# Layer 0 retrieval: the two tokens left over by groups of four share one full gather for two steps

## What was changed

In layer 0 each step now has 15 full gathers for 60 tokens. The rows of the two tokens left over go into one gather of 128 rows for two steps (4 heads), issued as the sixteenth gather of every odd step: partitions 0 to 63 hold the rows of the even step, 64 to 127 those of the odd one. So layer 0 has 62 gathers of 128 rows in place of 60 of 128 and 4 of 64; the number of rows is the same. To serve both halves, slots 62 and 63 of the window hold copies of tokens 60 and 61 (`x_win`, and `ident_twice` in the turn of `w_out`), ScalarE copies the indices and gates of column 15 apart from the others (`by_column`), and GpSimd spreads the gates of that column with a mask of its own. The buffers of `h_three` and `rest` follow from the new count.

```diff
--- before.py
+++ after.py
@@ -72,7 +72,9 @@
 PICKS = [SIDE * s for s in SLOTS]
 PER_GATHER = P // (TOPK * SIDE)
 GROUPS = 16
-GATHERS = [-(-n // PER_GATHER) for n in TOKENS]
+FULL = [n // PER_GATHER for n in TOKENS]
+PAIRED = TOKENS[0] % PER_GATHER
+PAIR_AT = TOKENS[0] - PAIRED
 AHEAD = [1, 2]
 SETS = P // TOPK
 STACK = 32
@@ -121,9 +123,14 @@
     return [SIDE * step + g for g in range(SIDE)]
 
 
+def last_two(layer, step):
+
+    return layer == 0 and step % 2 == 1
+
+
 def begun(layer, step):
 
-    return layer * STEPS * GATHERS[0] + step * GATHERS[layer]
+    return layer * (STEPS * FULL[0] + STEPS // 2) + step * FULL[layer] + (step // 2 if layer == 0 else 0)
 
 
 
...
@@ -264,8 +272,8 @@
         conv_n = part(KC, OWN)
         conv_h = part(KC, OWN)
         y_tok = part(BLOCK)
-        h_three = shaped(uv[H_AT][:, 0:2 * KC * PARTS * STACK], (2, KC, PARTS * STACK))
-        rest = [uv[REST_AT][0:PARTS * STACK, i * D:(i + 1) * D] for i in range(2)]
+        h_three = [shaped(uv[(begun(layer, 0) + H_AT) % UV][:, 0:2 * KC * PARTS * STACK], (2, KC, PARTS * STACK)) for layer in range(2)]
+        rest = [[uv[(begun(layer, 0) + REST_AT) % UV][0:PARTS * STACK, i * D:(i + 1) * D] for i in range(2)] for layer in range(2)]
 
 
         part = carve(scratch, 2832)
@@ -324,12 +332,9 @@
                 n += 1
             return n
 
-        def gather_rows(layer, q):
-            return TOPK * SIDE * (min(TOKENS[layer], PER_GATHER * (q + 1)) - PER_GATHER * q)
-
         def gathers(layer, step):
 
-            return [(begun(layer, step) + q, q) for q in range(GATHERS[layer])]
+            return [(begun(layer, step) + q, q) for q in range(FULL[layer] + last_two(layer, step))]
 
         def block_end(name, b):
 
@@ -424,13 +429,18 @@
             pool.wait_ge(S("pool_step"), 1)
             pool.affine_select(out=ident[:, :], in_=ident[:, :], compare_op=ALU.not_equal, fill=1.0, base=0,
                                pattern=[[-1, P]], channel_multiplier=1).then_inc(S("c_ident"), 1)
+            pool.wait_ge(S("c_ident"), 1)
+            of, to = (v.rearrange("p (t k) -> p t k", k=SLOT) for v in (ident, ident_twice))
+            pool.tensor_copy(to[:, :, 0:WIN], of[:, :, 0:WIN])
+            pool.tensor_copy(to[:, :, WIN:SLOT], of[:, :, PAIR_AT:WIN]).then_inc(S("c_ident"), 1)
             for k in range(HALF):
                 f = pool.memset(freq[:, k:k + 1], float(np.float32(THETA) ** (-np.float32(k) / np.float32(HALF))))
             f.then_inc(S("c_freq"), 1)
 
             for c in X_CUTS[:-1]:
                 pool.wait_ge(S(f"in_x{c}"), 16)
-            pool.tensor_copy(x_win[:, :, :], x_all[:, :, 0:SLOT]).then_inc(S("x_kept"), 1)
+            pool.tensor_copy(x_win[:, :, 0:WIN], x_all[:, :, 0:WIN])
+            pool.tensor_copy(x_win[:, :, WIN:SLOT], x_all[:, :, PAIR_AT:WIN]).then_inc(S("x_kept"), 1)
             pool.iota(iota16[:, :], pattern=[[1, TOPK]], base=0, channel_multiplier=0,
                       allow_small_or_imprecise_dtypes=True)
             for a in range(TOPK):
@@ -478,9 +488,8 @@
                         if step == 0 and m == REST_AT:
 
                             pool.wait_ge(S(f"part{PARTS - 1}"), 2 + layer)
-                        r = gather_rows(layer, q)
-                        pool.indirect_dma_start(uv[n % UV][0:r, :], None, t[f"uv{layer}"],
-                                                bass.IndirectOffsetOnAxis(ap=idx[0:r, sg, q:q + 1], axis=0)
+                        pool.indirect_dma_start(uv[n % UV][:, :], None, t[f"uv{layer}"],
+                                                bass.IndirectOffsetOnAxis(ap=idx[:, sg, q:q + 1], axis=0)
                                                 ).then_inc(S(f"uv_landed{n % UV}"), 16)
                         if m == (2 if step else REST_AT - 1):
 
@@ -488,10 +497,15 @@
                             if sg >= 2:
                                 before = sg - 1
                                 pool.wait_ge(S("wv_ready"), begun(before // STEPS, before % STEPS))
-                            pool.tensor_tensor(gate_w[:, sg % 2, :].rearrange("p (q k) -> p q k", k=COLS),
-                                               gate_t[:, sg, :].unsqueeze(2).broadcast_to([P, GROUPS, COLS]),
-                                               tok_mask[layer].unsqueeze(1).broadcast_to([P, GROUPS, COLS]),
-                                               ALU.mult).then_inc(S("gate_spread"), 1)
+                            n_full = FULL[layer]
+                            f = pool.tensor_tensor(gate_w[:, sg % 2, 0:n_full * COLS].rearrange("p (q k) -> p q k", k=COLS),
+                                                   gate_t[:, sg, 0:n_full].unsqueeze(2).broadcast_to([P, n_full, COLS]),
+                                                   tok_mask[0].unsqueeze(1).broadcast_to([P, n_full, COLS]), ALU.mult)
+                            if last_two(layer, step):
+
+                                f = pool.tensor_tensor(gate_w[:, sg % 2, n_full * COLS:], gate_t[:, sg, n_full:].broadcast_to([P, COLS]),
+                                                       tok_mask[1], ALU.mult)
+                            f.then_inc(S("gate_spread"), 1)
 
 
         def slab_ready(pe, n):
@@ -545,7 +559,11 @@
                 pe.wait_ge(S("block_taken"), blk - 1)
             for c in range(BLOCKS[name][3] // P):
                 cols = slice(c * P, (c + 1) * P)
-                a = pe.transpose(bank[6 + blk % 2][:, cols], block_out[:, blk % 2, cols], ident[:, :])
+                if name == "w_out":
+
+                    a = pe.matmul(bank[6 + blk % 2][:, cols], block_out[:, blk % 2, cols], ident_twice[:, :], start=True, stop=True)
+                else:
+                    a = pe.transpose(bank[6 + blk % 2][:, cols], block_out[:, blk % 2, cols], ident[:, :])
             a.then_inc(S("turned"), 1)
 
         def pe_peer(pe, layer):
...
@@ -841,6 +859,7 @@
 
             pe.wait_ge(S("gm_done"), 2)
             multiply(pe, "w_out", 0, cat, range(4, KC))
+            pe.wait_ge(S("c_ident"), 2)
             turn(pe, "w_out", 0)
             pe_peer(pe, 0)
 
@@ -918,15 +937,24 @@
                 act.wait_ge(S("gate_shift"), STEPS * layer + step + 1)
                 act.activation(gate_e[picked], shift[picked], ACT.Exp, accum_out=gate_sum[picked, 0:1]).then_inc(S("gate_exp"), 1)
 
+            def by_column(to, of, step, ready):
+
+                sg, n = STEPS * layer + step, FULL[layer]
+                if layer == 0:
+                    half = slice(0, P // 2) if step % 2 == 0 else slice(P // 2, P)
+                    both = sg + 1 - step % 2
+                    act.activation(to[half, both, n:n + 1], of[half, n:n + 1], ACT.Copy)
+                act.activation(to[:, sg, 0:n], of[:, 0:n], ACT.Copy).then_inc(ready, 1)
+
             def indices(step):
                 sg = STEPS * layer + step
                 act.wait_ge(S("idx_by_expert"), sg + 1)
-                act.activation(idx[:, sg, :], bank[3][:, 0:GROUPS], ACT.Copy).then_inc(S("idx_ready"), 1)
+                by_column(idx, bank[3][:, 0:GROUPS], step, S("idx_ready"))
 
             def gates(step):
                 sg = STEPS * layer + step
                 act.wait_ge(S("gate_by_expert"), sg + 1)
-                act.activation(gate_t[:, sg, :], bank[3][:, GROUPS:2 * GROUPS], ACT.Copy).then_inc(S("gate_ready"), 1)
+                by_column(gate_t, bank[3][:, GROUPS:2 * GROUPS], step, S("gate_ready"))
 
             def split(i, n):
 
...
@@ -1587,16 +1615,16 @@
         c["halo"] = _np.where(gate_slot, 0.0, NEG)[:, None]
         part = _np.arange(P)
         pair = _np.arange(SETS)
-        masks, sels, toks = [], [], []
+        masks, sels = [], []
         for layer in range(2):
             slots, side, per = SLOTS[layer], SIDE, PER_GATHER
             slot, group = part % slots, part // slots
             masks.append(((slot % per)[:, None] == pair // side) & (group[:, None] == pair % side))
             sels.append((slot // per)[:, None] == _np.arange(GROUPS))
-            toks.append((part // (TOPK * side))[:, None] == _np.where(_np.arange(COLS) < per, _np.arange(COLS), -1))
         c["set_mask"] = _np.concatenate(masks, axis=1).astype(f32)
         c["group_sel"] = _np.concatenate(sels, axis=1).astype(f32)
-        c["tok_mask"] = _np.concatenate(toks, axis=1).astype(f32)
+        each = part[:, None] // (TOPK * SIDE)
+        c["tok_mask"] = _np.concatenate([each == _np.arange(COLS), each % PAIRED == _np.arange(COLS)], axis=1).astype(f32)
         c["v_gain"] = a["gm_v_gain"][0].reshape(4, P).T
         rope = _np.concatenate([a["mla_q_gain"][0, NOPE:], a["mla_k_gain"][0, NOPE:]])
         c["rope_gain"] = _np.broadcast_to(rope, (P, 2 * ROPE))
```

More of the change, by code:

```diff
@@ L158, in build @@
         ident = sb("ident", [P, P])
+        ident_twice = sb("ident_twice", [P, P])
         ones = sb("ones", [P, P])
@@ L564, in stacks @@
                     for c in range(KC):
```

(10 more changed lines are left out.)

## What the kernel has to compute

```python
def peer_layer(h, w_q, sub_keys, expert_u, expert_v):
    ...
    def retrieve(xb):
        q = (xb @ w_q).reshape(T, PEER_HEADS, 2, PEER_HALF)
        s = jnp.einsum('thcd,chnd->thcn', q, sub_keys, ...)
        top_s, top_i = lax.top_k(s, PEER_TOPK)
        ...
        best_s, best_pos = lax.top_k(cand_s..., PEER_TOPK)
        idx = ...                                  # 16 experts for each token and head
        gate = jax.nn.softmax(best_s, axis=-1)
        act = jax.nn.gelu(jnp.einsum('thkd,td->thk', expert_u[idx], xb))
        return jnp.einsum('thk,thkd->td', gate * act, expert_v[idx])
```

## The kernel as it stood

| what | value |
|---|---|
| median of 3 runs | 469.02 us (468.58 to 472.72) |
| profiled execution, its own time | 473.99 us |
| span of the profiled core (core 1, the slowest) | 472.2 us |
| spans of the 8 cores | 459.6 to 472.2 us |
| busy shares PE / DVE / ACT / POOL | 77% / 53% / 30% / 25% |
| DMA queue of the gathers (software) | 98.57 MB, 64.5% of the 16 DMA engines' span |
| read from HBM | 145.44 MB, 308 GB/s over the span |
| chain that ended last, largest line | DMA sb_arena<-uv,sb_idx, 45% |

### Its profile

How to read it: one execution, slowest core, us unless ns; L and a number is a source line. 1 busy time by engine, 2 the same in 40 slices (tenths; PEclk the granted TensorE clock), 3 DMA queues, 4 the chain that set the end, 5 groups by cost and what they waited for, 6 DMA issues and landing times.

```text
span 472.2 us, 5864 instructions; the slowest of 8 cores (459.6 to 472.2 us)
## 1 busy us (share of the span) xinstructions
PE 364.5 (77%) x2051; PEld 132.7 (28%) x2051; DVE 252.4 (53%) x699; ACT 141.6 (30%) x383; POOL 116.0 (25%) x180
## 2 busy tenths in 40 slices
PE   6999798688796789767777786789967667676665
PEld 4433454443121112111111111258746311111100
DVE  1734642834944675347643433348548887663443
ACT  2154442652421141111411111153544424141111
POOL 2201000160333332323322321006502443323300
PEclk9999988868867655667675757789985775555555
DMA  7999999989999999999999999689998999999993
GB/s 196 321 328 329 333 325 322 313 238 319 337 326 285 322 325 330 276 325 339 330 334 282 314 341 334 158 242 305 347 335 309 318 328 346 339 342 337 340 329 165
DMA packets 27598, 145.96 MB, mean 309 GB/s; under 512 B 3248, under 2 KB 3632, under 8 KB 15408
## 3 DMA queue, kind: packets, MB, share of 16 engines
q0 software_dynamic: 13600, 98.57, 64.5%
q1 hardware_dynamic: 13824, 47.00, 30.6%
q10 hardware_dynamic: 144, 0.02, 0.0%
HBM read 145.44 MB, written 0.13 MB: 308 GB/s over the span
## 4 chain that ended last, share of the span: by engine, by line
DMA 47%; PE 25%; DVE 11%; issue 9%; ACT 5%; POOL 2%; SPq 0%; DVEq 0%; POOLq 0%; ACTq 0%
DMA sb_arena<-uv,sb_idx 45%; PE wide L525 8%; DVE sb_junk L1254 5%; PE bank L650 5%; DMA sb_ring<-w_in 2%; PE bank L706 2%; PE wide L633 1%; PE bank L708 1%; POOL sb_arena L482 1%; PE bank L723 1%; ACT sb_wv L1001 1%; PE wide L548 1%; PE bank L762 1%; PE wide L762 1%; ACT sb_acts L994 1%
## 5 line engine op out<-in xcount | busy, mean ns | idle before, releaser
L1254 DVE SCALAR_TENSOR_TENSOR sb_junk<-wide,sb_arena 128x1024 bf16<-128x1024 f32 x96 | 117.5, 1224 | 141.7 <-DMA sb_arena<-uv,sb_idx 98.3
L650 PE MATMUL bank<-sb_arena,sb_wv 128*64 128x512 f32 (+1 forms) x512 | 133.6, 743 | 74.6 <-ACT sb_wv L1001 74.1
L482 POOL DMA_INDIRECT sb_arena<-uv,sb_idx x96 | 92.6, 964 | 264.5 <-PE bank L650 179.9
L633 PE MATMUL wide<-sb_stack,sb_sel 96*128 96x512 bf16 x192 | 83.5, 532 | 0.0
L994 ACT ACTIVATE sb_acts<-sb_dots 128x1 f32<-128x1 f32 x96 | 19.6, 204 | 204.9 <-DVE sb_junk L1254 204.9
L650 PEld LDWEIGHTS bank<-sb_arena,sb_wv 128*64 128x64 f32 (+1 forms) x512 | 22.5, 155 | 144.0 <-ACT sb_wv L1001 140.2
L525 PE MATMUL wide<-sb_ring,sb_h_win 128*32 128x128 f32 (+2 forms) x640 | 47.5, 345 | 6.3 <-ACT sb_stack L940 4.7
L633 PEld LDWEIGHTS wide<-sb_stack,sb_sel 96*128 96x128 bf16 x192 | 12.5, 107 | 95.9 <-issue 81.1
L525 PEld LDWEIGHTS wide<-sb_ring,sb_h_win 128*64 128x64 f32 (+1 forms) x640 | 34.1, 146 | 15.5 <-ACT sb_stack L940 5.2
L1001 ACT ACTIVATE sb_wv<-sb_gate_w,sb_acts 128x4 f32<-128x4 f32 x96 | 28.7, 299 | 3.2
L373 POOL TENSOR_TENSOR sb_arena<-sb_arena,sb_consts 128x992 f32<-128x992 f32 x4 | 8.7, 2164 | 36.7 <-DVEq L1506 36.7
(11 more groups left out here) (257 smaller groups left out, 368.0 us busy)
## 6 DMA issues: line engine op xcount, KB each, us to landing
sb_ring<-w_q SPq DMA_DIRECT2D x32, 512.0 KB, 19.8
sb_ring<-pw SPq DMA_DIRECT2D x24, 512.0 KB, 15.9
sb_ring<-w_in SPq DMA_DIRECT2D x8, 512.0 KB, 16.4
sb_ring<-w_out SPq DMA_DIRECT2D x8, 512.0 KB, 19.6
sb_ring<-w_in SPq DMA_DIRECT2D x8, 336.0 KB, 8.8
sb_arena<-uv,sb_idx POOLq DMA_INDIRECT x96, 21.1
sb_ring<-mla_w_uq SPq DMA_DIRECT2D x3, 384.0 KB, 16.6
sb_ring<-mla_w_ukv SPq DMA_DIRECT2D x2, 512.0 KB, 18.3
```

Source lines behind the costliest of these rows:

```text
L482: pool.indirect_dma_start(uv[n % UV][0:r, :], None, t[f"uv{layer}"], bass.IndirectOffsetOnAxis(ap=idx[0:r, sg, q:q + 1], axis=0)).then_inc ...
L633: a = pe.matmul(wide[n % 2][:, cols], sel[:, col * P:(col + 1) * P], stack[which][:, cols], start=True, stop=True)
L650: a = pe.matmul(bank[0][tile * slots:(tile + 1) * slots, 0:width], wv[:, n % WV, at:at + slots], uv[n % UV][:, D + width * tile:D + width ...
L1254: dve.scalar_tensor_tensor(out=junk[:, :], in0=wide[n % 2][:, :], scalar=1.0, in1=uv[n % UV][:, 0:D], op0=ALU.mult, op1=ALU.mult, accum_ou ...
```

## Expected

The gathers' DMA was taken to bound the kernel; inner partial gathers (3.5 to 5.5 us) and the tail (2.5 to 3.5 us), less 0.3 us and a larger last gather, gave about 7 us: 462.0 us, range 456.0 to 468.0.

## Timing with the edit

Faster: a run takes 1.4% less time than it did.

The changed kernel takes 464.74 us (median of 6 runs, 463.64 to 468.79); the kernel before, run beside it, takes 471.64 us (6 runs, 468.58 to 473.45). The ratio is 0.9864, with a 95% interval of 0.9819 to 0.9909, so the change saves 1.4%, or some 6.4 us. Medians here are over all executions, ratios leave out those in which the cores of one die ran slower than the others, and the rows shown of the kernel with filled gathers come from such a slower one. The profiled core of after is core 1 with a span of 462.5 us; the eight spans are 456.0 to 462.5 us.

A forecast was written before the change was run, and what follows sets the result against it.

The forecast's parts named there:

- The DMA bounds layer 0, and the count of rows is not what changes.: Layer 0: gather transfers, 45% of the span, bound the kernel; rows fetched stay the same, so counting bytes says no change.
- Products, value rounds and issues that go away are worth nothing.: Layer 0: two products, two value rounds and two issues go away, but none of them is what ends last.
- The reason given for the slow stretches: Around a 64-row gather in layer 0: rows seemed unevenly spread over the engines, 281 GB/s over 9 us, 1.2 us lost.
- Three inner partial gathers: Layer 0: each of three inner partial gathers gives back 1.2 to 1.8 us, together 3.5 to 5.5 us.
- The end of layer 0, where the last gathers are awaited: Tail of layer 0, DMA 0.36 and 0.11 busy for 4 us while the convolution waits: gives 2.5 to 3.5 us.
- The way to the other side: Rival: stragglers come from engine drift or other cores' traffic; nothing returns, added costs 1 to 2 us, time 470.5 us.
- a last gather twice as large: End of layer 0: counted against the gain, with no price of its own.
- 0.3 us for the extra ScalarE copy ahead of the first gather: Ahead of the first gather's issue: an extra ScalarE copy costs 0.3 us, counted against the gain.

## Review

### Why the prediction was right in its size and wrong in its mechanism

The main cause: while a partial gather (64 rows onto partitions 0 to 63) lands, the DMA moves rows at about half the rate, 170 GB/s over 5 us against 320 at the same time after the change, so such a gather costs as much as one of 128 rows, and the changed kernel has none. With the 64 rows put on every second partition and nothing else changed (the products then read other rows than were fetched, at the same work), the kernel took 463.58 us against 470.95 us (ratio 0.983, interval 0.975 to 0.991), the whole gain of the change (0.9864, 0.9819 to 0.9909); with the changed kernel's shared gather split into two gathers of 64 rows by halves of the partitions it was nearly all lost again (469.26 us, ratio 0.9973), and with the same split by even and odd partitions it stayed (465.43 us, ratio 0.9877).

- **The DMA bounds layer 0, and the count of rows is not what changes.** Right. The rate in 160 to 210 us of core 1 rose from 316 to 336 GB/s at a busy share of 1.00 and 0.99. Filling the partial gathers to 128 rows, 2.1 MB more, did not make the kernel slower (469.98 against 470.95 us), but it was 6.4 us slower than the kernel with 64 rows on every second partition, about what 2.1 MB take at 336 GB/s.
- **Products, value rounds and issues that go away are worth nothing.** Right. The kernel with the rows on every second partition keeps all 64 gathers, products and value rounds of layer 0 and has the whole gain.
- **The reason given for the slow stretches: "as if the 64 rows were spread unevenly over the engines".** Wrong. The trace shows them spread evenly: wherever a DMA engine's packets could be followed through a gather of 64 rows it carried 4 of them (92 stretches, 16 of any other number but the 8 of a full gather). And all 16 engines were busy in the dip (share 0.95 to 1.01) with half the bytes. What was slow was each row: 0.78 us for 8 KB in the dip against 0.39 us at the same time after the change. What sets this is the partitions written, as the two ways to split one gather show, at 469.26 and 465.43 us. The Trainium skill, page "SBUF — State Buffer", section "Door 1: The DMA port swizzle (why `[64,N]` ≈ `[32,N]`)", states a reason: partitions 0 to 63 are reached through 8 of the 16 ports, so "0..63 covers no more ports than 0..31". The runs agree in kind: half the partitions, half the rate (170 GB/s against 320 over 5 us), and all of it back on even partitions, which by that map lie on all 16 ports. That the ports are the cause is the page's; the runs show only that the place of the rows is.
- **Three inner partial gathers (all but the last of layer 0) at 1.2 to 1.8 us.** Right: 1.4, 1.4 and 1.6 us, mean of the eight cores, product by product against the kernel with the rows on even partitions, 4.4 us in all; the first of them scatters from -3.8 to 5.9 us between the cores. It is about what half a gather costs at the full rate (0.52 MB at 336 GB/s is 1.6 us): a partial gather takes the time of a full one.
- **The end of layer 0, where the last gathers are awaited, 2.5 to 3.5 us.** Mis-sized: 1.95 us, mean of the eight cores (0.7 to 2.9 us). It had been read from core 1 alone, the slowest, where the same comparison gives 2.5 us. Core 1 saved 13.4 us in layer 0 (197.0 to 183.6 us), the mean core 6.9 us (189.4 to 182.5 us), and the metric moved by about 6.4 us. So a stretch of the slowest core in one execution did not tell what the cause costs.
- **The way to the other side: the lag between engines is their own drift or other cores' traffic, nothing comes back, 470.5 us.** It did not come. The time from the first to the last landing of one gather grew in layer 0 from 2.1 to 4.7 us in the kernel before, and only from 2.1 to 2.7 us with the 64 rows on every second partition (means of the eight cores, some landings missing in the records).
- **Against the gain: a last gather twice as large.** It was given no price, and none is seen: layer 0 takes 182.5 us with it and 182.7 us with a last gather of 64 rows on every second partition (means of the eight cores).
- **Against the gain: 0.3 us for the extra ScalarE copy ahead of the first gather.** Mis-sized, and of no weight. The copy of 64x1 takes 0.16 us, but the next starts 0.07 us after it:

```profile
94.49 0.16 ACT L946 ACTIVATE sb_idx<-bank 64x1 int32<-64x1 f32 x1 [0.33 <-PE bank L632]
94.56 0.16 ACT L947 ACTIVATE sb_idx<-bank 128x15 int32<-128x15 f32 x1
```

- **The time.** 462.0 us was forecast from a median of 469.02 us, 7 us less; 464.74 us was measured where before took 471.64 us beside it, 6.9 us less by the medians and 6.4 us by the ratio. The gain of 7 us was right within 0.6 us, though its reason was wrong, and that is not all skill: the terms had been read off as lost time in the trace, so they held whatever caused the loss, and the end of layer 0, put too high by about 1 us, is hidden in the scatter of the total. The difference of 2.7 us to the forecast is mostly that the kernel before was itself slower in the later runs than in its first three.

What stays open: of the 6.9 us that the mean core saves in layer 0, its span shows 4.8 us (464.6 to 459.8 us). The first gather of layer 0 was issued 0.6 to 3.4 us later on six cores and 1.6 and 1.7 us earlier on two, and the time from the last product of layer 0 to the last of layer 1 was 1.3 us longer on average (158.3 to 159.6 us). One execution of each kernel does not tell that from scatter: over the six kernels this stretch is 158.3 to 160.8 us, shortest in the kernel before and 160.8 us both in the kernel with filled gathers and in the one with the split by halves. On core 1 the DMA moved 308 GB/s in 370 to 390 us of the changed kernel and 326 before; why is not shown.

### What to carry to other kernels

In this kernel a gather of 64 rows of 8 KB onto partitions 0 to 63 cost as much as one of 128 rows onto all of them. Such a gather can be filled up with other work, or its rows spread over all partitions with a partition step in the destination. The first took changes throughout the kernel. The second gave the same time here with one slice, but the code that reads the rows has to follow them, which in that run it did not. Partitions 64 to 127 alone, other row counts and other row sizes were not tried. And look at GB/s beside the busy share: here a share near 1 with half the bytes meant slow rows, not idle engines.

### What the runs showed of the hardware

- An 8 KB row costs a DMA engine 0.39 us when the gathers spread over 128 partitions and 0.78 us on average over the 5 us in which rows crowd into partitions 0 to 63. The same 64 rows on every second partition show no dip (311 to 360 GB/s in windows of 3 us).
- A gather of 128 rows puts 8 rows on each of the 16 DMA engines and one of 64 rows puts 4, whether they go to partitions 0 to 63 (92 stretches of 4 rows in the packets of the kernel before) or to every second partition (283). So the crowding is not one of engines.
- The crowding outlasts its rows: 0.52 MB for one partial gather, but the rate stayed low for 6 us, then ran above the steady rate (410 GB/s) for some 3 us. Part of what the dip holds up is given back at once, so the loss is 1.4 to 1.6 us, not what the depth of the dip suggests.
- Two gathers behind one another on opposite halves do not make up for each other: 240 GB/s for 6 us, at a share of 1.01.
- A lag stays behind. In the kernel before, core 1, the time between the first and the last of the 16 engines' landings of one gather grew by 1.4 to 1.7 us with each partial gather (table below). On average over the eight cores it grew from 2.1 to 4.7 us in layer 0, in the kernel with the rows on every second partition from 2.1 to 2.7 us (some landings are missing in the records). Which engines lag is not shown.

```
core 1, median of the gathers in each stretch      us from first to last landing
before the first partial gather                     2.5
between the first and the second                    4.2
between the second and the third                    5.6
behind the third                                    7.1
layer 1, full gathers only                          3.0
```
